# Prompt attention scores from one fp32 copy of queries and keys instead of high and low parts

## The chip, the cores and the metric

The kernel runs on one core of a Trainium2 chip. The metric is the time of one execution on the device in microseconds (us). The engines are PE (TensorE matmul; PEld is its weight load), DVE (VectorE), ACT (ScalarE), POOL (GpSimd) and SP, which here only issues DMAs.

## The reference

One inference step of a small decoder: an HGRN2 layer, then a layer of multi-head latent attention (MLA), each followed by a squared-ReLU MLP, for a prompt of 1024 tokens behind 16 learned tokens and for 8 decoding sequences. All data is float32. What the change touches is the scores of the prompt's attention:

```python
def mla_scores(q_lat, q_rope, ckv, krope):
    s = jnp.einsum('bqhr,bkr->bhqk', q_lat, ckv) + jnp.einsum('bqhp,bkp->bhqk', q_rope, krope)
    return s.astype(jnp.float32) * ATTN_SCALE
s = jnp.where((k_pos[None, :] <= q_pos[:, None])[None, None], s, MASK_VALUE)
p = jax.nn.softmax(s, axis=-1)
```

There are 8 heads, with 128 query dimensions without rotation and 64 rotated ones (rope), a latent of 256 and values of 128 per head.

## The kernel before

Everything is kept transposed: features lie on the 128 partitions, the T = 1050 tokens (3 x 350) along the free axis. Most products are made of three fp32r products of rounded high parts and remainders ("lo"): hi x lo, lo x hi, hi x hi (`products`, L179 to L187, in the order of `ORDER`, L176). The stages follow each other, each in a block of its own: `hgrn`, a projection, an MLP, `latents` (the shared keys), `query_latent`, `prompt_attention`, `sample_attention` (decoding), a projection, an MLP, `finish`.

`prompt_attention` (L1445 to L1885) works in 64 units. A unit is one head h and one tile i of 128 query tokens; within a head the tiles come in the order `ORDER_ROWS` = 3, 0, 2, 1, 7, 4, 6, 5. A unit's keys are the first (i + 1) x 128. For each head, keys and values are first expanded from the latent: pieces "q" (3 of 350 columns), "k" (2 of 512), and for each pair of heads "v" (4), "rope" (3) and "turn" (3, the rotation's product with a constant matrix, L1611). The pieces of head h + 1 are made between the units of head h, where `between` (L1423) puts them: a tuple after the scores and one after the values of each step. All these pieces go through one PSUM bank (`FILL_BANK`); PE waits (`before_in_bank`) until the piece ahead has left it. The first head's pieces (`FIRST`, `FIRST_V`) use six banks.

PE's order at unit s is: transpose the probabilities of s (L1647), at every fourth unit transpose finished output rows (`turn_out_rows`, L1655), scores of s + 2 (L1635 and L1638), pieces, values of s (L1665, plain fp32), pieces. Both kinds of transposes write the two banks of `k.M` in turn, so each group of four waits until ScalarE has copied the group before last out. DVE's order: row maxima of s + 2 (`maxima`, L1847 to L1849), the pieces' way out, the unit's output rows (L1858). ACT's order: copy the transposed probabilities (L1731), high parts of pieces (`high`, L1704 and L1707), exponentials of s + 2 (L1721), further high parts and the high part of the rope queries (`split_high`, L1714).

The scores of a unit are computed in chunks of up to 512 keys. Each chunk has five fp32r products: three of query and key parts on 128 partitions (L1635), and two of the rope part (L1638), for which high and low parts of the 64 rope query features are stacked on the 128 partitions (`qr`), against the rope key's low part and high part, each stored twice (`kr_lo`, `kr_hi`). A query piece goes from PSUM to `q32` (DVE, L1790), its high part is rounded from there (ACT, L1704), its low part is the difference (DVE, L1796). A key piece is rounded by ACT straight from PSUM (L1707) and the difference is taken by DVE (L1802), which also frees the bank. The parts of a head's queries and keys lie in unused slices 3 to 7 of the activations' buffers `xg_hi` and `xg_lo`, two buffers for two heads in turn.

Of the kernel before, what the change touches and what calls it, by code (L numbers as in the profile page):

```python
# [6 lines left out]
F32 = mybir.dt.float32  # L7
# [124 lines left out]
def alloc_x(k, mem, name):  # L132

    k.xg_hi = mem.enter_context(k.nc.sbuf_tensor(f"xg_hi{name}", [P, KD, T], F32R))
    k.xg_lo = mem.enter_context(k.nc.sbuf_tensor(f"xg_lo{name}", [P, KD, T], F32R))
# [1013 lines left out]
def alloc_keys(k, mem):  # L1149
    keys = Keys()  # L1150

    def sb(name, shape, dt=F32):
        return mem.enter_context(k.nc.sbuf_tensor(name, shape, dt))

    keys.c_hi, keys.c_lo = (sb(n, [P, KC, T], F32R) for n in ("c_hi", "c_lo"))
    keys.kr_hi, keys.kr_lo = (sb(n, [P, T], F32R) for n in ("kr_hi", "kr_lo"))
    keys.cos, keys.sin, keys.rot = (sb(n, [P, w]) for n, w in (("cos", T), ("sin", T), ("rot", P)))
    return keys
# [20 lines left out]
def latents(k, keys):  # L1179
# [5 lines left out]
    with ExitStack() as mem:  # L1185
        def sb(name, shape, dt=F32):
# [8 lines left out]
        csq, csq_added, c_root, c_done, c_hi, kr_lin, roped, kr_hi, consts, tok_there = (  # L1195
            k.sem("c_" + n) for n in ("sq", "added", "root", "done", "hi", "kr_lin", "roped", "kr_hi",
                                      "consts", "tok"))
        c_lin, rot_clear = k.sem("c_lin"), k.sem("c_rot_clear")
        with nc.Block() as block:
# [22 lines left out]
            def _(act):  # L1222
# [30 lines left out]
                act.wait_ge(kr_hi, 2)  # L1253
# [29 lines left out]
            def _(dve):  # L1283
# [29 lines left out]
                for t in range(KC):  # L1313
# [131 lines left out]
def prompt_attention(k, keys, scratch):  # L1445
# [12 lines left out]
    highs = []  # L1458
    for x in pieces:
        if x[0] in "qk":  # L1460
            highs.append(x)
        if x[0] == "turn" and x[2] == NB - 1:
            highs.append(("split", 2 * x[1], 0))
        if x[0] == "q" and x[1] % 2 and x[2] == 1:
            highs.append(("split", x[1], 0))
    high_at = {x: n + 1 for n, x in enumerate(highs)}
# [26 lines left out]
    qn = [{"hi": k.xg_hi[:, 3 + b, :], "lo": k.xg_lo[:, 3 + b, :]} for b in range(2)]  # L1493
    kn = [{"hi": k.xg_hi[:, 5 + b, :], "lo": k.xg_lo[:, 5 + b, :]} for b in range(2)]
    qr = [k.xg_hi[:, 7, :], k.xg_lo[:, 7, :]]
    kr = (keys.kr_lo[:, :], keys.kr_hi[:, :])
    flat = k.G[:, :, :, :].rearrange("p a b n -> p (a b) n")
    with ExitStack() as mem:
# [3 lines left out]
        qr32 = sb("a_qr32", [P, T])  # L1502
        q32 = sb("a_q32", [P, 2, TC])
# [14 lines left out]
        hi_there, roped = sem("hi_there"), sem("roped")  # L1518
# [22 lines left out]
        with nc.Block() as block:  # L1541
# [45 lines left out]
            def _(pe):  # L1587
# [20 lines left out]
                def turn_piece(x):  # L1608
                    _, p, c = x
                    pe.wait_ge(piece_out, number["rope", p, c] + 1)  # L1610
                    return nc.tensor.matmul(bank(x)[:, 0:TC], keys.rot[:, :], qr32[:, cols(c)], start=True, stop=True)  # L1611
# [83 lines left out]
            def _(act):  # L1695
                act.dma_start(causal[:, :], dr["causal"]).then_inc(consts, 16)

                def high(x):
                    kind, h, c = x
                    if h >= 2:  # L1700
                        act.wait_ge(scored, FULL * (h - 1))
                    if kind == "q":
                        act.wait_ge(piece_out, number[x] + 1)
                        nc.scalar.activation(qn[h % 2]["hi"][:, cols(c)], q32[:, c % 2, :], ACT.Copy).then_inc(hi_there, 1)  # L1704
                    elif kind == "k":
                        act.wait_ge(piece_done, number[x] + 1)
                        nc.scalar.activation(kn[h % 2]["hi"][:, cols(c, KEY_COLS_1)], bank(x), ACT.Copy).then_inc(hi_there, 1)  # L1707

                def split_high(h):
                    at = slice((h % 2) * ROPE, (h % 2 + 1) * ROPE)  # L1710
                    act.wait_ge(roped, h // 2 + 1)
                    if h >= 2:
                        act.wait_ge(scored, FULL * (h - 1))
                    nc.scalar.activation(qr[h % 2][at, :], qr32[at, :], ACT.Copy).then_inc(hi_there, 1)  # L1714

# [30 lines left out]
                for x in FIRST:  # L1746
                    if x[0] in "qk":
                        high(x)
                    if x == ("turn", 0, NB - 1):
                        split_high(0)  # L1750
                exps(0)
                exps(1)
                for s in range(UNITS):
                    after_scores, after_values = between(s)
# [3 lines left out]
                    for x in after_scores:  # L1758
                        if x[0] in "qk":
                            high(x)  # L1760
# [4 lines left out]
                    for x in after_values:  # L1765
                        if x[0] in "qk":
                            high(x)
                        if x[0] == "turn" and x[2] == NB - 1:
                            split_high(2 * x[1])
                        if x[0] == "q" and x[1] % 2 and x[2] == 1:  # L1770
                            split_high(x[1])
# [6 lines left out]
            def _(dve):  # L1778
# [6 lines left out]

                def q_out(x):
                    _, h, c = x
                    at = q32[:, c % 2, :]
                    dve.wait_ge(piece_done, number[x] + 1)
                    nc.vector.tensor_tensor(at, bank(x)[:, 0:TC], k.rstd[:, cols(c)], ALU.mult).then_inc(piece_out, 1)  # L1790
                    freed(x)
                    dve.wait_ge(piece_out, number[x] + 1)
                    if c == NB - 1:
                        nc.vector.tensor_copy(k.q_one[:, h, :], at[:, SEQ - c * TC:NTOK - c * TC])
# [20 lines left out]
                def rope_out(x):  # L1815
                    _, p, c = x
                    dve.wait_ge(piece_done, number[x] + 1)
                    nc.vector.tensor_tensor(qr32[:, cols(c)], bank(x)[:, 0:TC], k.rstd[:, cols(c)],
# [3 lines left out]
                def turn_out_piece(x):  # L1822
                    _, p, c = x
                    at = cols(c)
                    dve.wait_ge(piece_done, number[x] + 1)
                    nc.vector.tensor_tensor(turned[:, :], bank(x)[:, 0:TC], keys.sin[:, at], ALU.mult).then_inc(piece_out, 1)
                    link(nc.vector.tensor_tensor(qr32[:, at], qr32[:, at], keys.cos[:, at], ALU.mult))
                    link(nc.vector.tensor_tensor(qr32[:, at], qr32[:, at], turned[:, :], ALU.add))
                    if c == NB - 1:
                        dve.sem_inc(roped, 1)  # L1830
                        for a in range(2):
                            nc.vector.tensor_copy(k.qr_one[:, 2 * p + a, :], qr32[a * ROPE:(a + 1) * ROPE, SEQ:NTOK])
# [29 lines left out]
                for x in FIRST:  # L1862
                    out(x)
                    if x == ("turn", 0, NB - 1):
                        split_low(0)
# [6 lines left out]
                for s in range(UNITS):  # L1872
# [6 lines left out]
                    for x in after_values:  # L1879
                        out(x)  # L1880
                        if x[0] == "turn" and x[2] == NB - 1:
                            split_low(2 * x[1])
                        if x[0] == "q" and x[1] % 2 and x[2] == 1:
                            split_low(x[1])
# [638 lines left out]
```

## Time and profile before

| | |
|---|---|
| three timed runs | 3263.16, 3271.95, 3274.47 us (median 3271.95) |
| profiled execution | 3266.1 us, span of its work 3264.3 us |
| PE busy | 2927.2 us, 90% of the span, 21729 matmuls |
| PE weight loads | 2772.6 us, 85% |
| DVE, ACT, POOL busy | 1371.4 us (42%), 527.5 us (16%), 785.3 us (24%) |
| mean granted clock of PE | 0.942 of full speed |

PE is the busy engine of the whole kernel. Prompt attention lies between about 1740 and 2100 us. A product in plain fp32 appears as two matmul records, one in fp32r as one record. Records overlap: the duration of one includes the time in which its last columns leave the array, so the distance from one record to the next, not the duration, tells what it costs. An idle time in brackets is that of the engine just before the row's work, and behind it is what ended it.

### The profile page before, as it was taken

The page shows a single profiled execution, that of the slowest core. Times are in us where ns is not written, and L with a number is a line of the kernel's source. Part 1 is how long each engine was busy: PE and PEld are TensorE (multiplying, and loading weights), DVE is VectorE, ACT ScalarE, POOL GpSimd, SP SyncE. Part 2 cuts the span into 40 slices and gives each one's busy share as a digit, 9 for nine tenths or more (in the row PEclk, how much of TensorE's full clock was granted, in tenths as well). Part 3 has the DMA queues.
Part 4 walks back from the last instruction along what each step waited for, and adds up shares of the span by engine and source line. Part 5 has one row for each costly group of instructions (what it writes and reads, how often), then busy time and mean ns, then how long its engine had stood idle before and what let it go on. Part 6 is the DMA issues. An engine that isn't in the chain of part 4 may idle for free. (4 is left out here: it accounts for less than half of the span.)

```text
span 3264.3 us, 51288 instructions
## 1 busy us (share of the span) xinstructions
PE 2927.2 (90%) x21729; PEld 2772.6 (85%) x21729; DVE 1371.4 (42%) x1689; ACT 527.5 (16%) x810; POOL 785.3 (24%) x455
## 2 busy tenths in 40 slices
PE   6999899749899999999866889699788999999998
PEld 6888888749899999999755888566588999999997
DVE  6466666641633333222545555334315333222333
ACT  3222222120200000000222333323102000000001
POOL 2112211012333333333211100001033333333331
PEclk9999999859999999999878999879799999999999
DMA  3111111020111111111110000246221111111112
GB/s 100 47 46 46 48 56 46 21 93 26 52 46 46 45 46 46 46 46 46 37 30 25 26 28 32 100 161 265 77 62 39 46 46 46 46 46 46 46 46 72
DMA packets 213553, 185.32 MB, mean 57 GB/s; under 512 B 22720, under 2 KB 201200, under 8 KB 211344
## 3 DMA queue, kind: packets, MB, share of 16 engines
q1 hardware_dynamic: 174544, 116.19, 11.8%
q0 software_dynamic: 4608, 41.95, 3.3%
q10 hardware_dynamic: 34240, 24.75, 2.5%
q8 instruction: 136, 2.23, 0.3%
q14 instruction: 25, 0.20, 0.0%
HBM read 163.97 MB, written 18.89 MB: 56 GB/s over the span
## 5 line engine op out<-in xcount | busy, mean ns | idle before, releaser
L157 POOL CAST w_hi<-w_raw 128x1024 fp32r<-128x1024 f32 (+3 forms) x206 | 210.1, 1020 | 2165.3 <-PEq L960 1530.7
L185 PE MATMUL G<-xg_lo_a,w_hi 128*128 128x350 f32 (+1 forms) x1980 | 464.3, 338 | 115.8 <-POOL w_lo L159 58.8
L159 POOL TENSOR_TENSOR w_lo<-w_raw,w_hi 128x1024 fp32r<-128x1024 f32 (+3 forms) x206 | 541.9, 2630 | 16.5
L185 PEld LDWEIGHTS G<-xg_lo_a,w_hi 128*128 128x128 f32 (+1 forms) x1980 | 343.2, 194 | 135.1 <-issue 61.9
L185 PE MATMUL G<-xg_hi_a,w_lo 128*128 128x350 f32 (+1 forms) x1980 | 449.8, 330 | 0.0
L185 PE MATMUL G<-xg_hi_a,w_hi 128*128 128x350 f32 (+1 forms) x1980 | 448.6, 330 | 0.0
L1123 DVE TENSOR_TENSOR h<-h,G 128x1050 f32<-128x1050 f32 x128 | 159.7, 1248 | 520.6 <-PE G L185 520.6
L185 PEld LDWEIGHTS G<-xg_hi_a,w_hi 128*128 128x128 f32 (+1 forms) x1980 | 350.4, 194 | 0.6
L185 PEld LDWEIGHTS G<-xg_hi_a,w_lo 128*128 128x128 f32 (+1 forms) x1980 | 348.7, 194 | 0.6
L185 PE MATMUL G<-a_hi,w_hi 128*128 128x350 f32 x1536 | 332.1, 324 | 0.0
L185 PE MATMUL G<-a_lo,w_hi 128*128 128x350 f32 x1536 | 332.1, 324 | 0.0
L185 PE MATMUL G<-a_hi,w_lo 128*128 128x350 f32 x1536 | 329.8, 322 | 0.0
L1065 ACT ACTIVATE a_hi<-ua 128x1050 fp32r<-128x1050 f32 x64 | 69.4, 1085 | 1222.4 <-DVE ua L1113 1222.4
L185 PEld LDWEIGHTS G<-a_lo,w_hi 128*128 128x128 f32 x1536 | 263.4, 189 | 0.0
L185 PEld LDWEIGHTS G<-a_hi,w_hi 128*128 128x128 f32 x1536 | 261.6, 189 | 0.0
L185 PEld LDWEIGHTS G<-a_hi,w_lo 128*128 128x128 f32 x1536 | 261.5, 189 | 0.0
L1110 DVE TENSOR_TENSOR ua<-G,rstd 128x1050 f32<-128x1050 f32 x64 | 80.1, 1252 | 403.8 <-PE G L185 403.7
L185 PE MATMUL G<-xg_lo_b,w_hi 128*128 128x350 f32 x960 | 209.2, 326 | 39.8 <-POOL w_lo L159 34.6
L185 PE MATMUL G<-xg_hi_b,w_lo 128*128 128x350 f32 x960 | 208.8, 326 | 0.0
L185 PE MATMUL G<-xg_hi_b,w_hi 128*128 128x350 f32 x960 | 208.2, 325 | 0.0
L185 PEld LDWEIGHTS G<-xg_lo_b,w_hi 128*128 128x128 f32 x960 | 164.6, 191 | 42.4 <-POOL w_lo L159 35.0
L1116 DVE TENSOR_TENSOR a_lo<-ua,a_hi 128x1050 fp32r<-128x1050 f32 x64 | 140.2, 2191 | 73.7 <-ACT a_hi L1065 73.7
(349 smaller groups left out, 3386.9 us busy)
## 6 DMA issues: line engine op xcount, KB each, us to landing
w_raw<-in_w_up SPq DMA_DIRECT2D x64, 512.0 KB, 4.1
w_raw<-in_w_down SPq DMA_DIRECT2D x64, 512.0 KB, 3.4
o_scratch<-o_head SPq DMA_DIRECT2D x8, 525.0 KB, 5.3
o_in<-o_scratch ACTq DMA_DIRECT2D x4, 1050.0 KB, 9.3
o_in<-a_scratch ACTq DMA_DIRECT2D x4, 1050.0 KB, 9.2
w_raw<-in_hg_wq SPq DMA_DIRECT2D x8, 512.0 KB, 4.3
w_raw<-in_hg_wf SPq DMA_DIRECT2D x8, 512.0 KB, 4.2
w_raw<-in_hg_wi SPq DMA_DIRECT2D x8, 512.0 KB, 4.2
```

The costliest lines, as they stand in the source:

```text
L157: nc.gpsimd.tensor_copy(high, raw).then_inc(k.w_hi_done, 1)
L159: nc.gpsimd.tensor_tensor(low, raw, high, ALU.subtract).then_inc(k.w_split, 1)
L185: last = nc.tensor.matmul(out, w(a, t), x(b, t, c), start=(t == 0 and (a, b) == ORDER[0]), stop=(t == nk - 1 and (a, b) == ORDER[-1]))
L1065: nc.scalar.activation(a_hi[:, half, j, :], a, ACT.Copy).then_inc(a_hi_there, 1)
L1110: nc.vector.tensor_tensor(in3(u), tile(k, (g0 + 1 + j) % 2), in3(k.rstd[:, :]), ALU.mult).then_inc(k.g_free, 1)
L1116: nc.vector.tensor_tensor(a_lo[:, half, j, :], a, a_hi[:, half, j, :], ALU.subtract).then_inc(a_ready, 1)
L1123: nc.vector.tensor_tensor(h, h, tile(k, (g0 + 1 + t) % 2), ALU.add).then_inc(k.g_free, 1)
```

## The change

The parts of queries and keys in `prompt_attention` are replaced by one fp32 copy of each, in buffers that alias the same memory as fp32 (`x_hi32`, `x_lo32`, at the addresses noted in `alloc_x`). The rope key is kept once in fp32, stored on both halves of the partitions. A chunk of scores is two plain fp32 products: queries and keys on 128 partitions, and rope queries and keys on the 64 partitions of the head's half. ScalarE's `high` and `split_high` are gone, and so are VectorE's subtractions; a key piece is copied out of PSUM by VectorE. Waits on finished scores of the last head that used a buffer move from ScalarE to VectorE (`reused`). The pieces themselves are still made from high and low parts.

```diff
@@ latents
-                nc.scalar.activation(keys.kr_hi[0:ROPE, :], kr32[:, :], ACT.Copy).then_inc(kr_hi, 1)
-                act.wait_ge(kr_hi, 1)
-                nc.scalar.activation(keys.kr_hi[ROPE:P, :], keys.kr_hi[0:ROPE, :], ACT.Copy).then_inc(kr_hi, 1)
+                for at in (0, ROPE):
+                    nc.scalar.activation(keys.kr[at:at + ROPE, :], kr32[:, :], ACT.Copy).then_inc(kr_twice, 1)
...
-                dve.wait_ge(kr_hi, 2)
-                link(nc.vector.tensor_tensor(keys.kr_lo[0:ROPE, :], kr32[:, :], keys.kr_hi[0:ROPE, :],
-                                             ALU.subtract))
-                link(nc.vector.tensor_copy(keys.kr_lo[ROPE:P, :], keys.kr_lo[0:ROPE, :]))
@@ prompt_attention
-        qr32 = sb("a_qr32", [P, T])
-        q32 = sb("a_q32", [P, 2, TC])
+        x_hi32, x_lo32 = (nc.alloc_sbuf_tensor_at(n, [P, KD, T], F32, offset=at)
+                          for n, at in (("a_x_hi32", k.xg_hi_at), ("a_x_lo32", k.xg_lo_at)))
+        qn, kn, qr = x_hi32[:, KQ:KQ + 2, :], x_hi32[:, KQ + 2:KQ + 4, :], x_lo32[:, KQ:KQ + 2, :]
@@ scores
+                    half = slice(b * ROPE, (b + 1) * ROPE)
                     if s >= 2:
                         pe.wait_ge(exp_there, s - 1)
                     if i == ORDER_ROWS[0]:
                         pe.wait_ge(piece_out, number["k", h, 1] + 1)
+                        pe.wait_ge(roped, h // 2 + 1)
                     for a in range(0, n_keys, 512):
                         at = slice(a, min(a + 512, n_keys))
-                        for x, y in ORDER:
-                            nc.tensor.matmul(slot(s)[:, at], qn[b][x][:, q], kn[b][y][:, at],
-                                             start=((x, y) == ORDER[0]), stop=False)
-                        for y in range(2):
-                            ins = nc.tensor.matmul(slot(s)[:, at], qr[b][:, q], kr[y][:, at], start=False, stop=(y == 1))
+                        nc.tensor.matmul(slot(s)[:, at], qn[:, b, q], kn[:, b, at], start=True, stop=False)
+                        ins = nc.tensor.matmul(slot(s)[:, at], qr[half, h // 2 % 2, q], keys.kr[half, at],
+                                               start=False, stop=True)
                     ins.then_inc(scored, 1)
@@ ScalarE: high() and split_high() and all their calls are removed
@@ VectorE
+                def reused(h):
+                    if h >= 2:
+                        dve.wait_ge(scored, FULL * (h - 1))
+
                 def q_out(x):
                     _, h, c = x
-                    at = q32[:, c % 2, :]
+                    at = qn[:, h % 2, cols(c)]
                     dve.wait_ge(piece_done, number[x] + 1)
+                    reused(h)
                     nc.vector.tensor_tensor(at, bank(x)[:, 0:TC], k.rstd[:, cols(c)], ALU.mult).then_inc(piece_out, 1)
                     freed(x)
...
-                    dve.wait_ge(hi_there, high_at[x])
-                    nc.vector.tensor_tensor(qn[h % 2]["lo"][:, cols(c)], at, qn[h % 2]["hi"][:, cols(c)], ALU.subtract)
 
                 def k_out(x):
                     _, h, c = x
-                    at = cols(c, KEY_COLS_1)
-                    dve.wait_ge(hi_there, high_at[x])
-                    nc.vector.tensor_tensor(kn[h % 2]["lo"][:, at], bank(x), kn[h % 2]["hi"][:, at],
-                                            ALU.subtract).then_inc(piece_out, 1)
+                    dve.wait_ge(piece_done, number[x] + 1)
+                    reused(h)
+                    nc.vector.tensor_copy(kn[:, h % 2, cols(c, KEY_COLS_1)], bank(x)).then_inc(piece_out, 1)
                     freed(x)
...
-                def split_low(h):
-                    at, other = (slice(a * ROPE, (a + 1) * ROPE) for a in (h % 2, 1 - h % 2))
-                    dve.wait_ge(hi_there, high_at["split", h, 0])
-                    nc.vector.tensor_tensor(qr[h % 2][other, :], qr32[at, :], qr[h % 2][at, :], ALU.subtract)
```

The rope pieces and turns write `qr` (two buffers for two pairs of heads in turn) where they wrote `qr32`; from the third pair on they wait for finished scores.

## Rows read from the trace of the kernel before

**Rows 1.** Windows: busy us (instructions) of PE, PEld, DVE, ACT, POOL, then clock
```profile
1740.00:2100.00 360.00, 316.24 (x2037) 284.77 (x2036) 191.20 (x472) 131.25 (x289) 31.83 (x44) 0.97 0.08 26
```
**Rows 2.** Waits of PE, 1740 to 2102 us: total us, times, longest
```profile
PE M L1655 <- ACT a_pt L1731: 12.4, 8, 3.0
PE G L1665 <- ACT a_pt L1731: 8.7, 19, 1.6
PE G L185 <- DVE a_q L1790: 7.5, 4, 1.9
PE G L185 <- DVE xg_lo_a L1802: 6.0, 4, 5.0
PE G L185 <- DVE a_turned L1826: 3.0, 3, 1.0
```
**Rows 3.** Timeline of PE at score chunks: start us, duration us, operation
```profile
1819.59 0.27 PE L1647 MATMUL M<-ident,prob 128*128 128x128 f32 x1
...
1821.78 0.39 PE L1638 MATMUL G<-kr_hi,xg_lo_a 128*128 128x512 f32 x1
...
1827.14 0.39 PE L1638 MATMUL G<-kr_hi,xg_lo_a 128*128 128x512 f32 x1
...
1827.76 0.28 PE L1638 MATMUL G<-kr_hi,xg_lo_a 128*128 128x128 f32 x1
...
1882.57 0.40 PE L1638 MATMUL G<-kr_hi,xg_hi_a 128*128 128x512 f32 x1
...
1883.51 0.33 PE L1638 MATMUL G<-kr_hi,xg_hi_a 128*128 128x384 f32 x1
...
1886.94 0.39 PE L1638 MATMUL G<-kr_hi,xg_hi_a 128*128 128x512 f32 x1
...
1887.65 0.28 PE L1638 MATMUL G<-kr_hi,xg_hi_a 128*128 128x256 f32 x1
```
**Rows 4.** Timeline of PE at plain fp32 products at full clock
```profile
1883.68 1.95 PE L1665 MATMUL G<-a_v,a_pt 128*128 128x128 f32 x16
...
2264.90 1.90 PE L2165 MATMUL M<-keys_turned,rstd 128*32 128x512 f32 x16
2266.61 1.05 PE L2170 MATMUL M<-ropes_turned,rstd 128*32 128x256 f32 x16
```
**Rows 5.** Timeline where the number of rows changes, and a window with its clock
```profile
136.83 2.05 PE L554 MATMUL M<-v_tok,k_one 24*128 24x128 f32 x16
...
138.81 0.75 PE L185 MATMUL G<-xg_lo_a,w_hi 128*128 128x350 f32 x3
...
2136.79 2.10 PE L2113 MATMUL G<-o_all,one_pt 128*128 128x260 f32 x4
2138.82 0.50 PEld L2114 LDWEIGHTS G<-o_all,one_pt 64*128 64x128 f32 x2 [0.66 <-issue]
2138.82 1.23 PE L2114 MATMUL G<-o_all,one_pt 64*128 64x260 f32 x2
...
2136.00:2142.00 6.00, 6.00 (x12) 2.97 (x11) 0.00 (x0) 0.00 (x0) 0.00 (x0) 0.50 0.00 0
```
**Rows 6.** Timeline of the copies and subtractions that PE waits for
```profile
1750.07 1.21 DVE L1796 TENSOR_TENSOR xg_lo_a<-a_q,xg_hi_a 128x350 fp32r<-128x350 f32 x1 [0.35 <-ACT xg_hi_a L1704]
...
1832.93 1.08 ACT L1714 ACTIVATE xg_hi_a<-a_qr 64x1050 fp32r<-64x1050 f32 x1 [2.59 <-DVEq L1830]
...
1834.63 1.09 PE L1655 MATMUL M<-ident,a_o_rows 128*128 128x128 f32 x4 [2.99 <-ACT a_pt L1731]
...
1863.00 1.25 DVE L1837 TENSOR_TENSOR xg_lo_a<-a_qr,xg_lo_a 64x1050 fp32r<-64x1050 f32 x1 [0.51 <-ACT xg_lo_a L1714]
...
1865.69 0.80 PE L185 MATMUL G<-c_lo,w_hi 128*128 128x512 f32 x1 [1.88 <-DVE a_q L1790]
```
**Rows 7.** Windows: the clock (last but two) behind a long wait
```profile
1835.00:1840.00 5.00, 5.00 (x22) 4.52 (x21) 1.33 (x3) 0.60 (x1) 0.00 (x0) 0.70 0.00 0
```
**Rows 8.** Timeline at the start of the stage behind latents
```profile
1671.84 12.80 DVE L1388 SCALAR_TENSOR_TENSOR xg_lo_a<-h,g_mix,xg_hi_a 128x1050 fp32r<-128x1050 f32 x8 [12.27 <-ACT xg_hi_a L1368]
```

More of the change, by code:

```diff
@@ L132, in alloc_x @@
 def alloc_x(k, mem, name):
+    k.xg_hi_at = k.nc.sbuf_base
     k.xg_hi = mem.enter_context(k.nc.sbuf_tensor(f"xg_hi{name}", [P, KD, T], F32R))
+    k.xg_lo_at = k.nc.sbuf_base
     k.xg_lo = mem.enter_context(k.nc.sbuf_tensor(f"xg_lo{name}", [P, KD, T], F32R))
@@ L1155, in alloc_keys @@
     keys.c_hi, keys.c_lo = (sb(n, [P, KC, T], F32R) for n in ("c_hi", "c_lo"))
-    keys.kr_hi, keys.kr_lo = (sb(n, [P, T], F32R) for n in ("kr_hi", "kr_lo"))
+    keys.kr = sb("kr", [P, T])
     keys.cos, keys.sin, keys.rot = (sb(n, [P, w]) for n, w in (("cos", T), ("sin", T), ("rot", P)))
@@ L1194, in latents @@
         g_c = sb("g_c", [P, KC])
-        csq, csq_added, c_root, c_done, c_hi, kr_lin, roped, kr_hi, consts, tok_there = (
-            k.sem("c_" + n) for n in ("sq", "added", "root", "done", "hi", "kr_lin", "roped", "kr_hi",
+        csq, csq_added, c_root, c_done, c_hi, kr_lin, roped, kr_twice, consts, tok_there = (
+            k.sem("c_" + n) for n in ("sq", "added", "root", "done", "hi", "kr_lin", "roped", "kr_twice",
                                       "consts", "tok"))
@@ L1252, in _ @@
                 act.sem_inc(tok_there, 1)
-                act.wait_ge(kr_hi, 2)
+                act.wait_ge(kr_twice, 2)
             @block.tensor
@@ L1457, in prompt_attention @@
     number = {x: n for n, x in enumerate(pieces)}
[L1458 to L1466, printed above, removed]
     turn_at, n_turns = {}, 0
@@ L1492, in prompt_attention @@
     w_of = {"hi": k.w_hi, "lo": k.w_lo}
[L1493 to L1496, printed above, removed]
     flat = k.G[:, :, :, :].rearrange("p a b n -> p (a b) n")
@@ L1517, in prompt_attention @@
         piece_done, piece_out = sem("piece_done"), sem("piece_out")
-        hi_there, roped = sem("hi_there"), sem("roped")
+        roped = sem("roped")
         scored, max_there, exp_there = sem("scored"), sem("max"), sem("exp")
@@ L1610, in turn_piece @@
                     pe.wait_ge(piece_out, number["rope", p, c] + 1)
-                    return nc.tensor.matmul(bank(x)[:, 0:TC], keys.rot[:, :], qr32[:, cols(c)], start=True, stop=True)
+                    return nc.tensor.matmul(bank(x)[:, 0:TC], keys.rot[:, :], qr[:, p % 2, cols(c)], start=True, stop=True)
                 def piece(x):
@@ L1696, in _ @@
                 act.dma_start(causal[:, :], dr["causal"]).then_inc(consts, 16)
[L1698 to L1714, printed above, removed]
                 def exps(s):
@@ L1744, in store_rows @@
                     act.dma_start(scratch[r // 2, :, cols(r % 2, 4 * P)], o_head[:, r % 2, :]).then_inc(o_stored[r % 2], 16)
[L1746 to L1750, printed above, removed]
                 exps(0)
@@ L1753, in _ @@
                 for s in range(UNITS):
-                    after_scores, after_values = between(s)
                     copy_turned(s)
@@ L1757, in _ @@
                         copy_rows(s // 4 - 1)
-                    for x in after_scores:
-                        if x[0] in "qk":
-                            high(x)
                     if s + 2 < UNITS:
@@ L1764, in _ @@
                         store_rows(s // 4 - 1)
[L1765 to L1771, printed above, removed]
                 copy_rows(UNITS // 4 - 1)
@@ L1817, in rope_out @@
                     dve.wait_ge(piece_done, number[x] + 1)
-                    nc.vector.tensor_tensor(qr32[:, cols(c)], bank(x)[:, 0:TC], k.rstd[:, cols(c)],
+                    if p >= 2:
+                        dve.wait_ge(scored, 2 * FULL * (p - 1))
+                    nc.vector.tensor_tensor(qr[:, p % 2, cols(c)], bank(x)[:, 0:TC], k.rstd[:, cols(c)],
                                             ALU.mult).then_inc(piece_out, 1)
@@ L1823, in turn_out_piece @@
                     _, p, c = x
-                    at = cols(c)
+                    at, qr_new = cols(c), qr[:, p % 2, :]
                     dve.wait_ge(piece_done, number[x] + 1)
                     nc.vector.tensor_tensor(turned[:, :], bank(x)[:, 0:TC], keys.sin[:, at], ALU.mult).then_inc(piece_out, 1)
-                    link(nc.vector.tensor_tensor(qr32[:, at], qr32[:, at], keys.cos[:, at], ALU.mult))
-                    link(nc.vector.tensor_tensor(qr32[:, at], qr32[:, at], turned[:, :], ALU.add))
+                    link(nc.vector.tensor_tensor(qr_new[:, at], qr_new[:, at], keys.cos[:, at], ALU.mult))
+                    link(nc.vector.tensor_tensor(qr_new[:, at], qr_new[:, at], turned[:, :], ALU.add))
                     if c == NB - 1:
@@ L1831, in turn_out_piece @@
                         for a in range(2):
-                            nc.vector.tensor_copy(k.qr_one[:, 2 * p + a, :], qr32[a * ROPE:(a + 1) * ROPE, SEQ:NTOK])
-                def split_low(h):
-                    at, other = (slice(a * ROPE, (a + 1) * ROPE) for a in (h % 2, 1 - h % 2))
-                    dve.wait_ge(hi_there, high_at["split", h, 0])
-                    nc.vector.tensor_tensor(qr[h % 2][other, :], qr32[at, :], qr[h % 2][at, :], ALU.subtract)
+                            nc.vector.tensor_copy(k.qr_one[:, 2 * p + a, :], qr_new[a * ROPE:(a + 1) * ROPE, SEQ:NTOK])
                 def out(x):
@@ L1863, in _ @@
                     out(x)
-                    if x == ("turn", 0, NB - 1):
-                        split_low(0)
                 for x in FIRST_V[:2]:
@@ L1880, in _ @@
                         out(x)
[L1881 to L1884, printed above, removed]
                 k.n_dve = link.base + link.n
```

2 lines of the change are left out of this document (1 added, 1 removed).

## The prediction

> **What bounds the kernel now.** I read the page first: PE is busy 90% of the span, the other engines 42% or less, and the chain of waits on it names no line of this stage, so the stage has to be read by itself. The windows view of 1740 to 2100 us [rows 1] is prompt attention: in 360 us PE is busy 316.2, VectorE 191.2, ScalarE 131.3, at a mean granted clock of 0.97. So TensorE bounds it, with 44 us of idle between its instructions. The waits view of PE [rows 2] says who ends that idle time: ScalarE's copies of turned probabilities (12.4 us ahead of the row transposes at L1655, 8.7 ahead of the value products at L1665) and VectorE's emptying of the one bank that all projection pieces share (7.5, 6.0, 3.0). Anything added to PE is therefore paid in full; what the change takes from ScalarE and VectorE is worth only what of those waits it ends.
>
> **The change, part by part.**
> *Passes of the score products.* A head has eight query tiles with 128 to 1024 keys, in chunks of up to 512: 6 of 512, 2 each of 384, 256, 128; over eight heads 48, 16, 16, 16. Before, a chunk is five fp32r products, one record each. Measured from the end of the record ahead to the end of its own last one [rows 3]: two chunks of 512 from 1819.86 to 1822.17, so 1.155 each; 384 keys 1882.97 to 1883.84 = 0.87; 256 keys 1887.33 to 1887.93 = 0.60; 128 keys 1827.53 to 1828.04 = 0.51. After, a chunk is two fp32 products, and an fp32 product shows as two records. Their price [rows 4]: sixteen records of 512 columns, four side by side in columns of the array, take 1.71 us from their start to the next group's, so 0.4275 for one; sixteen of 128 columns take 1.95 with the drain of the last, 0.122 at most and 0.107 (a quarter of 0.4275) at least, taken as 0.112. Four records: 1.71, 1.28, 0.855, 0.45. Difference: 48 x 0.555 + 16 x 0.41 + 16 x 0.255 - 16 x 0.06 = 26.6 + 6.6 + 4.1 - 1.0 = **+36.3 us**, all on PE's path.
> The Trainium skill (FP8 and Floating Point Precision, TensorE Precision Notes) counts four passes for true fp32; with one for the reduced reading that is 8 passes in place of 5 over 36,864 columns, +46 us at 2.4 GHz, an estimate by that page. The trace puts it lower, since the fp32r records of 512 columns stand 0.231 us apart.
>
> *A new shape.* The rope product is now on 64 partitions, between query-key products on 128. No score product did that before, but two places show such neighbours [rows 5]. At full clock, sixteen records on 24 rows start at 136.83 and the 128-row work behind them at 138.81: 1.98 for 16 x 0.112 = 1.79, so 0.19 for a switch. In the decode stage 128-row and 64-row fp32 products of 260 columns alternate as they will here: 2.03 us for four records whose stream at the half clock there (0.50) is 4 x 0.434 = 1.74, so 0.29. The weight load (PEld) starts at 2138.82 together with the first matmul behind the switch, after 0.66 of idle, so it is not loaded ahead, and the array runs empty first. Each chunk has two switches (into the rope product, and out of it into whatever follows): 96 x 2 = 192. At 0.19, the row at this stage's clock, **+36.5 us**; bounds are 0 (something else waits there anyway) and 192 x 0.29 = 56.
> The Trainium skill (TensorEngine Tiling (Array Packing), Tiling Modes, Key Properties) says that a change of tiling mode drains TensorE. By that rule the change pays 192 drains that its count of products hides, and the trace agrees; the page gives no figure.
>
> *ScalarE's copies and VectorE's subtractions go.* Their busy time is off the path; what counts is which PE waits they held [rows 6]. (a) In odd heads the high copy of the rope queries (1832.93) stands in ScalarE's queue ahead of the copy that PE's L1655 needs, and waits for VectorE's last turn: 2.99 us of PE idle at 1834.63. Without it ScalarE copies as soon as four tiles are transposed, and the wait becomes the 0.4 it is in even heads. Three such of 2.99 to 3.00: -7.8. (b) In even heads the rope low part (1.25 us, at 1863.00) stands in VectorE's queue ahead of the row maxima and of the third query piece; PE waits 1.88 for the bank at 1865.69, and 0.2 to 0.3 for ScalarE just before. What is late next is the piece's own way out (its end, 0.5 of multiplication), some 0.2 of wait: four such, -7.7. (c) The wait of 5.0 in the start-up, for the second key piece: the query low parts with their waits (the last 0.35 and 1.21, at 1750.07) push the turns by 1.6, the rope low part and its wait cost 1.95: -3.6, and 1.35 stays. (d) Three waits of 0.35 for the key low part: a plain copy takes its place and doesn't wait for ScalarE: -1.05. (e) Of the 8.7 at L1665, 1.0 is in (b), 2.4 lies in the last two steps behind all scores, and the remaining 5.3 are 0.3 to 0.8 behind a score product that grows by as much: -5.3. (f) The waits for turned and for the rope pieces hang on the row maxima, which start when scores end; they only shrink by the switch beside them: about -1.6. Sum **-27.1 us**.
>
> *The clock.* Behind long waits the granted clock falls to the lower level of 1.2 GHz: 1835 to 1840 shows 0.70 [rows 7]. There are five such stretches of about 3.4 us in the stage, each behind a wait of (a), (b) or (c); each costs 1.7 us, less where it falls into the wait itself. With these waits gone I let them all go: **-7.3 us** (0 if none goes).
>
> *The rest.* In the latents stage one rope key copy no longer waits for the other and VectorE drops two operations. VectorE is idle 12.27 us before the next stage's first work [rows 8], which the stage's stores hold back; nothing. The new waits of VectorE on finished scores of the head before, and of the first scores on turned rope queries, ask for things that are done: the writer runs a head ahead, and its two buffers take turns. If they weren't, row maxima and the bank's emptying would queue behind them, and PE behind those. Key copies are as long as the subtractions they replace. No DMA, no weight split and no queue of SP or POOL moves.
>
> Sum: 36.3 + 36.5 - 27.1 - 7.3 = +38.4 us. The profiled execution took 3266.1 us (span 3264.3) and becomes 3304.5. The three timed runs spread from 3263.2 to 3274.5, median 3271.95, mean 3269.9; I put the change on the mean: **3308 us**.
>
> **Rivals.**
> *The switches cost nothing* beyond what the passes cost: they would have to hide behind the 64-row products. 36.3 - 25.5 - 7.3 = +3.5, 3273 us, no measurable change. For it: elsewhere in the stage fp32r, transposes and fp32 follow each other without a gap. Against it: the decode rows, the same shapes in the same alternation. 0.10.
> *The slack is not given back and the clock falls more often.* In the decode rows the clock stayed at 0.50 with PE busy without a break (6.00 of 6.00 us), in just this alternation. If the scores can't lift the clock again once a wait has lowered it, each of five dips lasts about 10 us instead of 3.4: 5 x 5 = 25 lost where 7.3 were, +18 on the forecast; with half of the 27 us of waits staying, +31 to +32: 3340 us. For it: waits of 0.4 to 1.0 remain in odd heads. Against it: a stretch of 360 us now at 0.97. 0.13.
> *Faster: the 64-row product runs beside its neighbour.* It uses half of the array's rows; if its four passes (half of 4 x 0.4275 per chunk, 61 us over all) ran beside the next chunk's or the values' products, the sum is 36.3 - 61 - 27.1 - 7.3 = -59, 3211 us; from 24 us of such overlap on, with switches free, it is faster by more than noise. Against it: the decode rows show each pair at more than its stream, and the neighbour needs all rows. A milder form, cheaper fp32 passes, is excluded by [rows 4]. 0.05.
> The forecast, switches at about 0.19 with most waits gone: 0.72.
>
> **How the numbers follow.** The forecast's own range: switches at 0.09 to 0.29 (-19 to +20) and the clock's 7: 3287 to 3332. The side cases leave 0.15 to 0.20 outside that, so the range stays 3287 to 3332. About 0.3%, 10 us, is what a measurement of this kernel can tell from no change. Faster 0.05; same 0.09 (nearly all of the first rival); slower 0.86.
>
> **What would show it.** Score products: 384 records instead of 480, those of 512 columns about 0.59 long; start to start 0.43 inside a product, 0.6 across a switch. If 0.43 to 0.45 also across the switch, the first rival is right. PE's wait at L1655 falls from 12.4 to about 4.5, the bank waits on query and key pieces from 13.5 to about 2. The windows view of the stage: about 399 us instead of 360, clock 0.98 or more; a clock of 0.9 would be the second rival. Everything outside the stage stays within 2 us. A stage that grows by less than 20 us proves the sum wrong in its switches.

## The result and the profile after

The changed kernel takes 3313.36 us (median of 4 runs, 3310.59 to 3317.95), the kernel before 3270.11 us in the same series: 1.0136 times as long, 95% interval 1.0113 to 1.0158. The forecast was +38.4 us and 3308 us, with a range of 3287 to 3332; between the medians it is +43.2, between the two profiled spans (3264.3 and 3309.8 us) +45.5.

Where do these 45.5 us lie? I divide both spans at the same instructions: the first projection product of prompt attention (1737.50 us before, 1733.67 after) and the first transpose of the decode stage (2102.49 and 2135.03). Ahead of the stage -3.8 us, in code that hardly differs; in the profiles of the changed kernel and its variants alone this start lies anywhere from 1733.3 to 1737.1, so the 3.8 us are scatter. In the stage 364.99 to 401.36, **+36.4**. From there to the decode stage's second kind of transposes 17.4 to 30.8, **+13.4**, in a stage that the change doesn't touch. Behind it -0.4 us.

The stage, answering to [rows 1]: windows view of the stage before and after, between those instructions (length, busy us and instructions of PE, PEld, DVE, ACT, POOL, clock, DMA share, GB/s).

```profile
1737.50:2102.49 364.99, 318.74 (x2044) 287.30 (x2045) 191.20 (x473) 131.25 (x289) 33.17 (x47) 0.97 0.08 26
```
```profile
1733.67:2135.03 401.36, 378.57 (x1949) 258.93 (x1949) 166.53 (x441) 103.79 (x240) 33.01 (x47) 0.99 0.08 24
```

PE is busy 59.8 us longer and idle 23.5 us less (46.3 to 22.8). VectorE and ScalarE lose 25 and 27 us of work; all that this is worth is in PE's idle time.

Waits of PE in the stage after, answering to [rows 2]:

```profile
PE M L1640 <- ACT a_pt L1698: 5.2, 8, 1.4
PE G L1650 <- ACT a_pt L1698: 3.3, 9, 1.4
PE G L187 <- DVE a_turned L1782: 2.4, 3, 0.8
PE G L187 <- DVE a_x_hi L1757: 2.0, 1, 2.0
PE G L187 <- DVE a_x_hi L1747: 1.6, 4, 0.4
```

L1640 are the transposes of output rows (L1655 before), L1650 the value products (L1665), L1757 and L1747 the key and the query piece (L1802 and L1790). The score products, timeline of PE after, answering to [rows 3]:

```profile
1833.87 0.63 PE L1640 MATMUL M<-ident,a_o_rows 128*128 128x128 f32 x4 [0.40 <-ACT a_pt L1698]
1834.33 1.02 PE L1621 MATMUL G<-a_x_hi 128*128 128x512 f32 x2
1835.28 1.12 PE L1622 MATMUL G<-kr,a_x_lo 64*128 64x512 f32 x2
1836.34 0.91 PE L1621 MATMUL G<-a_x_hi 128*128 128x384 f32 x2
1837.18 0.91 PE L1622 MATMUL G<-kr,a_x_lo 64*128 64x384 f32 x2
1838.02 0.43 PE L187 MATMUL G<-xg_lo_a,w_hi 128*128 128x350 f32 x1
```

The rope product of 512 columns starts at 1835.28 and its neighbour on 128 rows at 1836.34: 1.06 us, where two records stream in 0.855 [rows 4]. The 384 columns behind take 0.84 for 0.641. These switches (a product on 64 rows next to one on 128, or the reverse) cost 0.20 us each. The first one of a unit costs less: from 1834.33 to 1835.28 are 0.95 for 0.855, so 0.10; other units of the trace show the same 0.95. The wait of 2.99 us ahead of L1655 [rows 6] is 0.40.

### The profile page after: what moved, and what is told of

Its sections match the earlier page's. It is cut to its first block and busy times, and to the rows that moved or that the text cites. A ratio compares the mean times of both kernels' runs of the same rounds, so it can differ in the third digit from the quotient of the medians.

```text
span 3309.8 us, 50998 instructions
## 1 busy us (share of the span) xinstructions
PE 2983.3 (90%) x21633; PEld 2741.6 (83%) x21633; DVE 1345.9 (41%) x1655; ACT 501.4 (15%) x762; POOL 786.8 (24%) x455
## 5 line engine op out<-in xcount | busy, mean ns | idle before, releaser
L187 PE MATMUL G<-xg_lo_a,w_hi 128*128 128x350 f32 (+1 forms) x1980 | 464.5, 338 | 114.7 <-POOL w_lo L161 59.8
```

Of the source, the lines that this page charges most:

```text
L187: last = nc.tensor.matmul(out, w(a, t), x(b, t, c), start=(t == 0 and (a, b) == ORDER[0]), stop=(t == nk - 1 and (a, b) == ORDER[-1]))
```

## Experiments on the stage

The experiments ran in three series, each on one chip beside the kernel before, whose medians were 3267.82, 3271.74 and 3266.13 us; a ratio is to the kernel before in the same series. The expectations start from 3313 us for the changed kernel and about 3270 for the kernel before, so where the series lies lower, compare the difference. Line numbers of the variants shift by one to three.

**No switches.** The rope key lies twice in 128 rows, once for each head of a pair, with zeros against the other head's queries.

```diff
-    keys.kr = sb("kr", [P, T])
+    keys.kr = sb("kr", [P, 2, T])
...
+                for b in range(2):
+                    link(nc.vector.memset(keys.kr[(1 - b) * ROPE:(2 - b) * ROPE, b, :], 0.0))
...
-                        ins = nc.tensor.matmul(slot(s)[:, at], qr[half, h // 2 % 2, q], keys.kr[half, at],
+                        ins = nc.tensor.matmul(slot(s)[:, at], qr[:, h // 2 % 2, q], keys.kr[:, b, at],
```

> The changed kernel, with the rope key laid out twice in 128 partitions, once per head of a pair, the other head's 64 rows zero: the rope product runs over all 128 rows, so all 192 pairs of switches between 128 and 64 rows are gone, with the same number of fp32 matmul records and the same columns; two memsets of 64x1050 are added ahead of the stage (about 2 us there). Theory A (a switch costs 0.20 us, as 1.06 against 0.855 us between the two 512-column products in the changed kernel's timeline): 192 x 0.20 = 38 us come off the score products; a third of that may come back as waits of PE that the faster units uncover. Stage 401 -> 363 to 376, kernel 3313 -> 3275 to 3290. Theory B (the 0.20 is not the switch but the key operand's read or the fp32 passes of the rope product): 3313 within 5. Theory C (the waits that went were slack that the longer products lent): if all 17 to 27 us of them come back, 3291 to 3302.

Measured: 3283.36 us, ratio 1.0047 (1.0033 to 1.0061). Timeline of PE:

```profile
1824.21 1.02 PE L1622 MATMUL G<-a_x_hi 128*128 128x512 f32 x2
1825.07 1.02 PE L1623 MATMUL G<-kr,a_x_lo 128*128 128x512 f32 x2
1825.93 0.38 PE L1622 MATMUL G<-a_x_hi 128*128 128x128 f32 x2
```
```profile
1737.08:2106.52 369.44, 343.64 (x1949) 270.00 (x1949) 165.55 (x441) 103.68 (x240) 32.94 (x47) 0.99 0.08 26
```

With the same records and columns, neighbours of 512 columns are now 0.86 apart in both directions. PE's busy time falls by 34.9 us, that is 0.18 on the mean for each of the 192 switches, between the 0.10 of a unit's first and the 0.20 of the others; the stage falls by 31.9, since 3.0 us of idle come back. Theory A holds; theory B is out, and C was right in direction only, with 3 us.

**Fewer switches.** Both 128-row products of a unit first, then both 64-row ones.

```diff
-                    for a in range(0, n_keys, 512):
-                        at = slice(a, min(a + 512, n_keys))
+                    chunks = [slice(a, min(a + 512, n_keys)) for a in range(0, n_keys, 512)]
+                    for at in chunks:
                         nc.tensor.matmul(slot(s)[:, at], qn[:, b, q], kn[:, b, at], start=True, stop=False)
+                    for at in chunks:
                         ins = nc.tensor.matmul(slot(s)[:, at], qr[half, h // 2 % 2, q], keys.kr[half, at],
```

> The changed kernel, with the two kinds of score products regrouped: in units of more than 512 keys both 128-row products are issued first and then both 64-row products. 32 of the 96 pairs of switches in a unit of two chunks go (64 single switches in all), nothing else changes. Theory A (a price per switch, 0.20 us): -64 x 0.20 = -12.8 us in the score products, kernel 3313 -> 3300 to 3305. Theory B (a price for each 64-row product, whatever stands ahead of it): 3313 within 3.

Measured: 3301.84 us, 1.0107 (1.0091 to 1.0122). Windows view of its stage:

```profile
1735.06:2123.79 388.73, 365.97 (x1948) 264.05 (x1949) 166.42 (x440) 103.80 (x240) 33.01 (x47) 1.00 0.08 25
```

It takes 388.73 us, 12.6 less than 401.36, all of it PE's busy time, which is 0.197 for each of 64 switches. The price belongs to the switch, not to the 64-row product.

**The old copy put back.** Only ScalarE's part of it, into the changed kernel.

```diff
+                    for x in between(s)[1]:
+                        if x[0] == "turn" and x[2] == NB - 1:
+                            act.wait_ge(roped, x[1] + 1)
+                            nc.scalar.activation(x_lo32[0:ROPE, KQ + 2, :], qr[0:ROPE, x[1] % 2, :], ACT.Copy)
```

> The changed kernel, with ScalarE's former copy of the even head's rope queries (64x1050) put back in its old place behind the turn's last column part; its result is used by nothing. VectorE's subtraction stays away. Theory A (that copy, which waits for VectorE's turn, holds up ScalarE's exponentials behind it and so PE): the three waits of about 3 us before the transposes of probabilities come back, +7.8 us, with the clock up to +13: kernel 3313 -> 3321 to 3326. Theory B (the wait was VectorE's alone, or the longer score products would have covered it): 3313 within 3.

Measured: 3328.89 us, 1.0179 (1.0165 to 1.0193), 3 us beyond the upper end of theory A. Its waits, timeline and windows (the clock is the last column but two):

```profile
PE M L1640 <- ACT a_pt L1698: 13.0, 8, 3.0
```
```profile
1840.70 0.63 PE L1640 MATMUL M<-ident,a_o_rows 128*128 128x128 f32 x4 [2.99 <-ACT a_pt L1698]
1841.17 1.50 PE L1621 MATMUL G<-a_x_hi 128*128 128x512 f32 x2
1842.60 2.07 PE L1622 MATMUL G<-kr,a_x_lo 64*128 64x512 f32 x2
1844.60 1.65 PE L1621 MATMUL G<-a_x_hi 128*128 128x384 f32 x2
```
```profile
1736.94:2156.48 419.54, 388.97 (x1949) 265.25 (x1949) 166.39 (x441) 106.77 (x243) 33.01 (x47) 0.97 0.07 23
...
1840.00:1845.00 5.00, 4.30 (x9) 1.59 (x10) 0.00 (x0) 1.64 (x4) 0.00 (x0) 0.66 0.01 3
1845.00:1850.00 5.00, 5.00 (x12) 2.85 (x12) 1.54 (x3) 0.49 (x1) 0.00 (x0) 0.50 0.00 0
1850.00:1855.00 5.00, 5.00 (x31) 4.68 (x31) 1.57 (x5) 0.61 (x2) 1.50 (x2) 0.82 0.30 105
```

The wait of 2.99 us is back to the hundredth, at L1640 5.2 becomes 13.0. Of the stage's +18.2 us these waits are 7.8; the other 10.4 are PE busy longer. Behind two of the three waits the clock is at its lower level of 1.2 GHz for some 10 us, which costs about 5 us each, with fp32 scores running then; behind the third it doesn't fall. In the kernel before [rows 7] it was also low behind two of these three waits, for 3.4 us each. At that level a rope product with its switch takes 2.00 us for 1.71 of stream, 0.29 for the switch.

**The split moved, in the kernel before.** All five products stay. First only the even head's split of the rope queries, then both, each one unit later in both queues:

```diff
+                    if s and any(x[0] == "turn" and x[2] == NB - 1 for x in between(s - 1)[1]):
+                        split_high(unit(s)[0] + 1)
...
+                    if ("q", unit(s)[0] + 1, 2) in after_scores and unit(s)[0] % 2 == 0:
+                        split_high(unit(s)[0] + 1)
...
-                        if x[0] == "turn" and x[2] == NB - 1:
-                            split_high(2 * x[1])
-                        if x[0] == "q" and x[1] % 2 and x[2] == 1:
-                            split_high(x[1])
```

(and the same for `split_low` on VectorE, the even head's ahead of `rows_out` and the odd head's behind it, with the count of high parts set to match; the first variant moves the even head's alone).

> The kernel before, with only the even head's split of the rope queries moved one unit later (the part that makes the waits of 2.99 us before the output rows' transposes); the odd head's split stays. Theory A (each of the two splits makes its own waits): PE's wait at L1655 falls from 12.4 to 4.6, -7.8, and one or two of the low stretches of the clock go, -2 to -4; the four waits of 1.9 at the query piece stay. Kernel 3271 -> 3259 to 3262. Rival (both splits needed to move for either wait to go): 3268 or more.

> The kernel before, with only the split of the rope queries into high and low parts moved: the even head's (ScalarE's copy and VectorE's subtraction) from the end of the unit in which the turn ends to the unit after it is needed for nothing, ahead of the odd head's, one unit later in each queue. All five products per chunk stay. Theory A (3 waits of 2.99 us for the even pair's turn and 4 of 1.9 us before the new query block were made by the splits' place in the two queues, not by the five products): -7.8 -7.7 = -15.5 us, and the low stretches of PE's clock that follow them go, -5.5: kernel 3270 -> 3250 (3248 to 3258). Theory B (the queues are full, and the deferred splits make a later wait of the same length): 3270 within 4.

Measured: 3255.02 us, 0.9962 (0.9949 to 0.9976), with one; 3241.51 us, 0.9923 (0.9910 to 0.9937), with both. Against 3266.13 and 3267.82 us that is -11.1 and -26.3; the second is more than its expectation of -12 to -22. Waits of PE in the stage, with one and with both, and the stage with both:

```profile
PE G L1665 <- ACT a_pt L1731: 8.7, 19, 1.6
PE G L185 <- DVE a_q L1790: 7.5, 4, 1.9
PE M L1655 <- ACT a_pt L1731: 4.6, 8, 1.6
```
```profile
PE G L1665 <- ACT a_pt L1731: 7.7, 15, 1.6
PE M L1655 <- ACT a_pt L1731: 4.6, 8, 1.6
PE G L185 <- DVE a_q L1790: 2.2, 4, 0.6
```
```profile
1735.71:2079.80 344.09, 312.06 (x2045) 282.96 (x2045) 190.92 (x473) 130.75 (x289) 33.21 (x47) 0.99 0.09 28
```

The even head's split held L1655 (12.4 to 4.6, exactly -7.8), the odd head's the query piece (7.5 to 2.2) and 1.0 at L1665. The stage becomes 355.94 and 344.09 us, -9.1 and -20.9. In the second PE is also busy 6.7 us less with the same products: that is the clock. Of the kernel before's five low stretches of about 3.4 us, four lay behind waits that these splits made (two at L1655, two at the query piece); all four are gone, and 1835 to 1840 us, at 0.70 before [rows 7], is at 1.00. The fifth lies in the start-up behind the wait of 5.0 us at L1802, which these splits don't touch; wait and stretch both stay, the stretch still about 3.4 us long (0.79 and 0.87 in 1755 to 1765 us, 0.95 and 0.71 before). PE's idle time in the stage falls by 14.2 us, to 32.0; the change took 23.5 of it. So most of what the change gave back is to be had without it.

## Experiments on the decode stage

The +13.4 us behind the stage were no chance. The wait that holds them, before and after:

```profile
PE G L2090 <- DMA late<-in_causal: 13.8, 1, 13.8
```
```profile
PE G L2035 <- DMA late<-in_causal: 27.2, 1, 27.2
```

It is 27.8, 27.5 and 26.8 in the three variants of the changed kernel above, and 14.4 and 13.8 in the two of the kernel before. What PE waits for are loads that SP issues, while POOL issues gathers of the decoding caches; each DMA is moved in packets by the same 16 engines. SP's queue at the start of the decode stage, timeline before and after:

```profile
2103.47 0.42 SPq L2015 DMA_DIRECT2D ropes<-out_krope_prompt  x1
...
2105.51 3.94 SPq L2019 DMA_DIRECT2D late<-in_causal  x8
```
```profile
2136.01 1.85 SPq L1960 DMA_DIRECT2D ropes<-out_krope_prompt  x1
...
2139.11 7.84 SPq L1964 DMA_DIRECT2D late<-in_causal  x8
```

DMA traffic in the first 5.8 us of the decode stage, before and after, and in two us later on after (queue: packets, MB, share of 16 engines; q1 is SP's, q0 POOL's gathers, q8 and q14 fetch instructions):

```profile
q1 hardware_dynamic: 2091, 1.32, 79.6%
q0 software_dynamic: 8, 0.13, 7.4%
q14 instruction: 1, 0.01, 0.6%
```
```profile
q1 hardware_dynamic: 1067, 1.06, 55.9%
q0 software_dynamic: 26, 0.43, 20.9%
q8 instruction: 1, 0.02, 1.6%
```
```profile
q0 software_dynamic: 114, 0.68, 82.3%
q1 hardware_dynamic: 115, 0.03, 6.5%
```

Before, nearly all of SP's packets have moved when the gathers begin. After, half of them are left, and from then on one small packet goes for each large packet of the gathers, until the gathers end at about 2163 us. POOL issues its first gather 1.2 us into the stage in both. In the first 4.6 us SP's queue moves nearly as much in both, 992 packets before and 913 after, about the whole first load. What is late is the 256 KB load behind it (rows of 256 bytes), whose issue takes 1.85 us instead of 0.42: before, its packets go ahead of the gathers, and after, beside them. The one further difference that the traces show at the start is the 16 KB fetch on q8: it comes 1 us into the stage after, and at 2123.3 us, 21 us into it, before. The rivals were the numbers of the stage's semaphores (the change removes one) and something that the changed stage leaves behind.

The fetch moved away in the changed kernel, and moved onto this place in the kernel before, with waits that are long fulfilled, in the latents stage ahead of a wait of 11 us:

```diff
+                for _ in range(200):    # 112 in the kernel before
+                    pe.wait_ge(k.w_split, 1)
                 pe.wait_ge(c_done, KC)
```

> The changed kernel, with 200 waits on a semaphore that has long been reached put into PE's program before a wait of 11 us in the latents stage (100 further instructions, no other effect). What is disputed: of the change's 45.5 us between the two profiled spans, 13.4 lie in the first transposes of the decode stage, which wait 27.2 us for SP's small loads instead of 13.8, in code that the change doesn't touch. Theory F (a 16 KB fetch of PE's instructions falls on the moment in which these loads start, because the changed program has fewer PE instructions ahead of that place; the loads fall behind and are then served packet by packet beside the large gathers): with the fetch about 100 instructions earlier in the stream the wait is back at 14, kernel 3313 -> 3300. Theory S (semaphore numbers) and theory T (something in the kept data of the changed stage): the wait stays at 27, 3313 within 3.

> The kernel before the change, with 112 waits on a semaphore that has long been reached in PE's program in the latents stage (56 further instructions). In the kernel before, the fetch of PE's instructions comes at 2123.3 us, some 56 instructions behind the place at which it comes in the changed kernel, 1 us into the decode stage. Theory F (the fetch beside the start of SP's loads makes the wait): with the fetch moved onto that start, PE's wait of 13.8 us becomes 27, and the kernel before becomes 3271 -> 3284. Rival (the padding of the experiment before helped in another way): 3271 within 3, wait 13.8.

> The changed kernel with one further semaphore that nothing uses, so that the decode stage's semaphores have the numbers that they had before the change. Theory S (semaphore numbers): PE's wait at the first transposes of the decode stage falls from 27.2 to 14 us. Theory F (the instruction fetch): it stays at 27, kernel 3313 within 5.

Measured. Changed kernel, fetch moved: 3306.43 us, ratio 1.0112 (1.0096 to 1.0127), wait 15.1, the fetch some 14 us ahead of the decode stage. Kernel before, fetch moved in: 3279.01 us, 1.0034 (1.0022 to 1.0046), wait 27.2, and SP's rope load takes 1.95 us to issue. Spare semaphore: 3315.92 us, wait 28.9. PE's wait in the three, in this order, each with SP's packets in the first 5.8 us where it was moved:

```profile
PE G L2037 <- DMA late<-in_causal: 15.1, 1, 15.1
...
q1 hardware_dynamic: 2052, 1.31, 82.3%
```
```profile
PE G L2092 <- DMA late<-in_causal: 27.2, 1, 27.2
...
q1 hardware_dynamic: 1065, 1.06, 56.5%
q0 software_dynamic: 29, 0.48, 21.4%
q8 instruction: 1, 0.02, 1.7%
```
```profile
PE G L2037 <- DMA late<-in_causal: 28.9, 1, 28.9
```

The fetch's place makes and unmakes the wait in both kernels: in the kernel before, +12.9 us between the medians for +13.4 in the wait, as expected. A semaphore's number does not, and neither does what the changed stage leaves behind. In the changed kernel the wait came to 15.1 us for an expected 14, and the median stayed 6 us above the expected 3300. The 7 us between the medians of the changed kernel with and without it (3313.4 in another series) are less than the 12.1 us in the wait; by the spans it is 10.9.

The other half of the mechanism, the turns with the gathers, is tested by holding the gathers back until the loads have landed:

```diff
+                pool.wait_ge(rows_in, (4 + HEADS) * 16)
                 for n in range(every):
```

> The changed kernel, with POOL's first gathers of the decode stage waiting until SP's twelve loads of that stage have landed. Theory Q (the loads' small packets take turns with the gathers' large ones): SP's 1.35 MB land in about 4 to 6 us when alone, so PE's wait of 27.2 us at the first transposes shrinks to 3 to 6; the gathers land some 5 us later, beside work that PE now has: kernel 3313 -> 3290 to 3297. Theory R (the loads are slow by themselves): the wait stays above 20, and the gathers' delay adds to it: 3313 to 3320.

> The changed kernel with POOL's first gathers behind SP's loads once more, for its profile: PE's wait at the first transposes of the decode stage 4 to 8 us instead of 27.2, time 3293 to 3299.

Measured: 3295.96 us, 1.0074 (1.0060 to 1.0088). That is the median of six executions; one of them, the profiled one, took 10,890 us with PE busy 98% of it, and the ratio leaves it out. What it was stays open. One more execution, profiled: 3291.05 us, wait 7.0 us, where the fetch still falls on the loads:

```profile
PE G L2036 <- DMA late<-in_causal: 7.0, 1, 7.0
...
q1 hardware_dynamic: 2088, 1.32, 78.5%
...
q8 instruction: 1, 0.02, 1.2%
```

Here the issue of the 256 KB load takes 1.27 us, still more than 0.42, and yet 2088 packets have moved in the first 5.8 us, as many as in the kernel before. So the fetch costs little by itself; its price is that the loads meet the gathers.

**Both edits on each kernel.** The gathers behind the loads, with the splits moved in the kernel before, and with the zero-padded rope key in the changed one.

> The kernel before with both edits that the experiments point to: the rope splits one unit later and POOL's first gathers behind SP's loads. If the two are independent: 3241.5 less what the second takes from a wait of 13.8, of which 3 to 6 stay: 3231 to 3235. If the gathers' delay of about 5 us comes back at the decode stage's first pages: 3236 to 3242.

> The changed kernel without both of its costs: the rope key zero-padded to 128 partitions (no switches) and POOL's first gathers behind SP's loads. If the two add up: 3283.4 - 17 to -20 = 3263 to 3267, a little below the kernel before (3270). If the earlier end of the stage brings the gathers' delay onto the path: 3270 or more.

Measured: 3237.39 us, 0.9894 (0.9879 to 0.9909), the fastest version; its decode wait is 7.4 us instead of 13.8, its stage 344.65. By the ratios the gathers' edit gives 0.29% there, some 9 us; 3237.39 lies in the second interval of the expectation, but its series lies 3.9 us higher, so the two cases aren't told apart. The changed kernel without its two costs: 3261.61 us, 0.9985 (0.9976 to 0.9994). In this one the fetch comes some 2.4 to 3.2 us into the decode stage, against 0.8 to 1.6 in the padded kernel alone, whose PE program is the same; so the program's length is not the only thing that places the fetch, and what else does stays open. Plain fp32 scores on 128 rows, with the gathers behind, are thus a hair faster than the kernel before, and 0.9% (by the two ratios) slower than that kernel with both edits.

## Why the prediction was right, and where it was not

*Passes, +36.3.* The padded kernel has them without switches: PE is busy 24.9 us longer than before (343.64 to 318.74), clock gains already off. The four low stretches that moving the splits took away were worth 6.7; the fifth, in the start-up, is gone too, worth 1.7 at the prediction's price. That makes 33.3 us, an estimate, 3 us below the forecast; it can't be had apart from the clock more closely.

*Switches, +36.5 at 0.19.* Right: 0.20 in the timeline (0.10 for a unit's first, which the prediction didn't foresee), 0.197 by regrouping, 34.9 us by taking all away. The term came from two places outside the stage, and the lower clock's 0.29 [rows 5] came back too, in the kernel with the old copy. The Trainium skill (TensorEngine Tiling (Array Packing), Tiling Modes, Key Properties) says that a change of tiling mode drains TensorE. These runs agree, with 0.20 us.

*Waits, -27.1.* Measured -23.5, most parts a little short. (a) -7.8 forecast: shown apart as -7.8 twice, by leaving it out and by putting it in; after, L1640 keeps 5.2 instead of 4.6. (b) 7.5 to 1.6 instead of 0.8. (c) 5.0 to 2.0 instead of 1.35. (d) 1.0 to nothing, as forecast. (e) and (b) at L1665: 8.7 to 3.3 instead of 2.4. (f) -1.1 instead of -1.6: the waits for row maxima hang on ends of scores that moved along.

*Clock, -7.3.* Behind 1740 us no stretch of the stage is low after; 1735 to 1740 is at 0.79, behind the wait of 15.0 us ahead of the stage, and that one was not in the term. That the stretches hang on waits (a) and (b) is shown by the splits moved. For (c) it is argued: wait and stretch stayed together there, and in the changed kernel, with a wait of 2.0 us, the stretch is gone. What they gave back is 6.7 and about 1.7, so 8.4.

*The sum of the stage.* +38.4 forecast, +36.4 measured: PE's busy time came out 5.7 lower (59.8 for 65.5: passes 3.0, switches 1.6, clock 1.1), the waits gave 3.6 less, and the two cancel in part.

*The rest, 0.* This step failed. "Everything outside the stage stays within 2 us" is wrong by +13.4 us. The time was right to 5 us in part by luck: 3.8 us of scatter and 2.0 us of the stage went the other way. With the decode wait unchanged the profiled run would have shown +32 us, which the range holds too. I had argued that no DMA of the change moves, which is true; I had not counted that the program of an engine gets shorter, and that its instructions are fetched by DMA.

*The rivals.* That switches cost nothing is out by three measurements. That the 64-row product runs beside its neighbour is out: in the changed kernel the two follow each other at stream plus switch. The rival of the clock didn't happen, and its sum is wrong as it stands: the forecast had already taken the 7.3 off, so 25 us lost are +25 on it and not +18, and with half of the waits staying about +38, 3347 us instead of 3340. Its length of 10 us for a low stretch came from no row. But its mechanism exists: with the three waits of 2.99 us put back, two low stretches of 10 us come with them in the changed products, and PE is busy 10.4 us more. That kernel is 15.5 us above the changed one by the medians.

## What to carry to other kernels

Count the changes of row count between neighbouring products, not only their passes: at 0.10 to 0.20 us a piece they cost as much here as the passes did, and padding the smaller operand with zeros takes them away for two memsets, since the columns stay the same. Before exchanging arithmetic to relieve a queue, look at which instruction in it waits for what: moving two splits a unit later was worth 26 us here. And where small loads that PE needs start beside large gathers, let the gathers wait, for the order between them can hang on things that no edit aims at.

## What the runs showed of the hardware that was not expected

With a 16 KB fetch of instructions on q8 at the start of a group of small loads, the issue of a 256 KB load takes 1.3 to 2.0 us instead of 0.42 (1.85 after, 1.95 with the fetch moved in, 1.27 with the gathers held back). Where the gathers are not held back, its packets then fall beside theirs. Small packets (some 256 bytes) and the gathers' packets (6 KB on the mean there) on different queues are served one for one (115 beside 114 in 2 us), so that a late queue of small ones lasts as long as the large ones. Why a single fetch, busy some 1.5 us on one DMA engine by its share, lengthens that issue, stays open. That the fetch is of PE's instructions follows from the experiments: waits added to PE's program alone moved it.

In the kernel with the old copy two of three waits of 2.99 us were followed by about 10 us at the lower clock, with fp32 score products and switches behind them; in the kernel before two of three were followed by 3.4 us, with five fp32r products behind them. The third was followed by no fall in either. These runs do not tell whether the kind of product or the switches make the difference.
